# Low parts of the memory weight tiles: from GpSimd to VectorE, with the forget gate's products later

### What is the reference?

```python
def second_block(x, mem, ...):
    x = x + _hybrid_mixer(_rmsnorm(x, g_mix), w_in, b_forget, ...)
    x = x + _memory_cross_attention(_rmsnorm(x, g_mem_q), _rmsnorm(mem, g_mem_kv), w_q_mem, w_kv_mem, w_o_mem)
    ...
def _hybrid_mixer(h, w_in, b_forget, ...):
    proj = h @ w_in
    qa, ka, va, qb, kb, vb, fl, ga, gb = jnp.split(proj, IN_OFFSETS, axis=-1)
    log_f = jax.nn.log_sigmoid(fl + b_forget)
    cum = jnp.cumsum(log_f, axis=1).transpose(0, 2, 1)
    ...
def _memory_cross_attention(h, mem_n, w_q, w_kv, w_o):
    k, v = jnp.split(mem_n @ w_kv, 2, axis=-1)
    ...
```

### What does the change do?

GpSimd's loop over the 16 low parts is taken out. VectorE makes them, at stated places among the residual's last tiles, the norm's blocks and the forget gate's steps. ScalarE's high parts 9 to 13 stand at other blocks of the norm, and TensorE's forget products stand later among the weight tiles.

```diff
@@ GpSimd
-            def kv_low(j):
-                t = T_KV + j
-                hi, lo = KV_PLACE[KV_SLOT[j]]
-                pool.wait_ge(S["w_hi"], t + 1)
-                nc.gpsimd.tensor_tensor(lo, raw[:, t % 2, :, :], hi.bitcast(F), ALU.subtract).then_inc(S["w_split"], 1)
-            for j in range(16):
-                kv_low(j)
@@ ScalarE
-            norm_hi("x1", {2: [lambda: kv_high(9), lambda: keys_hi(1)],
-                           3: [lambda: values_raw(1), lambda: kv_high(10)], 4: [lambda: kv_high(11)],
-                           5: [lambda: values_hi(1)], 6: [lambda: kv_high(12)],
-                           7: [lambda: keys_hi(2), lambda: kv_high(13)]})
+            norm_hi("x1", {1: [lambda: kv_high(9)], 2: [lambda: kv_high(10), lambda: keys_hi(1)],
+                           3: [lambda: kv_high(11)], 4: [lambda: values_raw(1), lambda: kv_high(12)],
+                           5: [lambda: values_hi(1)], 7: [lambda: keys_hi(2), lambda: kv_high(13)]})
@@ VectorE
-            residual_pair("out", T_OUT, True, "x1", 3)
+            def kv_low(j):
+                t = T_KV + j
+                hi, lo = KV_PLACE[KV_SLOT[j]]
+                dve.wait_ge(S["w_hi"], t + 1)
+                nc.vector.tensor_tensor(lo, raw[:, t % 2, :, :], hi.bitcast(F), ALU.subtract).then_inc(S["w_split"], 1)
+            kv_low(0)
+            residual_tile("out", T_OUT, True, 0, 3)
+            kv_low(1)
+            add_square("out", "x1", 0, 3)
+            kv_low(2)
+            residual_tile("out", T_OUT, True, 1, 3)
+            add_square("out", "x1", 1, 3)
+            kv_low(3)
+            kv_low(4)
             dve.wait_ge(S["fl_in"], 32)
             nc.vector.memset(wfl_both[:, :, 8:32].bitcast(F), 0.0).then_inc(S["fl_z"], 1)
+            kv_low(5)
             norm_rstd("x1")
+            kv_low(6)
             dve.wait_ge(S["fl_exp"], 1)
             nc.vector.tensor_tensor(wfl_both[:, :, 32:40], wfl[:, :, :], wfl_both[:, :, 0:8].bitcast(F), ALU.subtract
                                     ).then_inc(S["fl_z"], 1)
-            norm_scale("x1")
+            kv_low(7)
+            norm_scale("x1", meanwhile={1: [lambda: kv_low(8)], 2: [lambda: kv_low(9)], 3: [lambda: kv_low(10)],
+                                        4: [lambda: kv_low(11)], 5: [lambda: kv_low(12)], 7: [lambda: kv_low(13)]})
+            kv_low(14)
...
                                            op0=ALU.mult, op1=ALU.max).then_inc(S["fl_z"], 1)
+            kv_low(15)
             dve.wait_ge(S["fl_exp"], 4)
@@ TensorE
             keys(1, 1)
             values(1, 0)
+            values(1, 1)
             forget(0)
-            values(1, 1)
+            keys(2, 0)
             forget(1)
-            keys(2, 0)
             forget(2)
+            values_turned(1)
+            keys(2, 1)
             forget(3)
-            values_turned(1)
             forget(4)
-            keys(2, 1)
+            values(2, 0)
             forget(5)
-            values(2, 0)
+            values(2, 1)
             forget(6)
-            values(2, 1)
             forget(7).then_inc(S["fl_proj"], 1)
             keys(3, 0)
```

### What does the profiler show before the change?

How to read it: one execution, slowest core, us unless ns; L and a number is a source line. 1 busy time by engine, 2 the same in 40 slices (tenths; PEclk the granted TensorE clock), 3 DMA queues, 4 the chain that set the end, 5 groups by cost and what they waited for, 6 DMA issues and landing times.

```text
span 1198.3 us, 14520 instructions; the slowest of 8 cores (1187.8 to 1198.3 us)
## 1 busy us (share of the span) xinstructions
PE 1137.0 (95%) x5900; PEld 929.4 (78%) x5900; DVE 691.2 (58%) x918; ACT 534.2 (45%) x751; POOL 239.2 (20%) x122
## 2 busy tenths in 40 slices
PE   6967999999999999999999988999999999989898
PEld 1356888888888888888878887887778787767786
DVE  1655875285636764486574547534441425888887
ACT  2440544344432443244532344444344435878664
POOL 0203412241214221341122354000010120001210
PEclk9997999999999999999999999999999999999999
DMA  9986401431132303231233343612130228996893
GB/s 269 260 133 207 109 24 38 167 93 36 36 133 82 89 18 118 76 110 32 74 113 117 100 130 97 244 36 106 36 123 1 106 71 261 317 347 231 297 338 140
DMA packets 30770, 159.21 MB, mean 133 GB/s; under 512 B 4968, under 2 KB 5096, under 8 KB 19056
## 3 DMA queue, kind: packets, MB, share of 16 engines
q1 hardware_dynamic: 24656, 130.36, 34.6%
q10 hardware_dynamic: 6048, 27.92, 7.5%
HBM read 148.79 MB, written 4.23 MB: 128 GB/s over the span
## 4 chain that ended last, share of the span: by engine, by line
PE 76%; DVE 9%; DMA 9%; ACT 3%; issue 1%; POOL 1%; SPq 1%; ACTq 0%; DVEq 0%
PE ps L2239 11%; PE ps L2241 11%; PE ps L2240 11%; DMA raw<-in_w_stream_dram 4%; DMA ada<-in_w_ada_dram 4%; PE ps L2891 3%; PE ps L2896 3%; PE ps L2886 3%; PE ps L2519 3%; PE ps L2254 3%; PE ps L2256 3%; PE ps L2258 3%; PE ps L2496 3%; PE ps L2676 2%; PE ps L2678 2%; PE ps L2677 2%
## 5 line engine op out<-in xcount | busy, mean ns | idle before, releaser
L2239 PE MATMUL ps<-act_hi,w_hi 128*128 128x512 f32 x480 | 191.3, 399 | 18.0 <-POOL w_lo L584 17.3
L2241 PE MATMUL ps<-act_hi,w_lo 128*128 128x512 f32 x480 | 188.5, 393 | 0.0
L2240 PE MATMUL ps<-act_lo,w_hi 128*128 128x512 f32 x480 | 188.0, 392 | 0.0
L582 POOL CAST w_hi<-raw 128x1024 fp32r<-128x1024 f32 x39 | 42.8, 1097 | 435.5 <-PE ps L2241 154.0
L2239 PEld LDWEIGHTS ps<-act_hi,w_hi 128*128 128x128 f32 x480 | 90.7, 189 | 35.7 <-POOL w_lo L584 17.7
L2241 PEld LDWEIGHTS ps<-act_hi,w_lo 128*128 128x128 f32 x480 | 90.5, 189 | 20.2
L2240 PEld LDWEIGHTS ps<-act_lo,w_hi 128*128 128x128 f32 x480 | 90.7, 189 | 16.3
L584 POOL TENSOR_TENSOR w_lo<-raw,w_hi 128x1024 fp32r<-128x1024 f32 x39 | 99.3, 2546 | 3.1
L863 ACT ACTIVATE pt_hi<-ps 128x640 fp32r<-128x640 f32 (+1 forms) x64 | 43.5, 680 | 123.9 <-PE ps L2496 123.9
L1727 DVE TENSOR_TENSOR pt_lo<-ps,pt_hi 128x640 fp32r<-128x640 f32 (+1 forms) x64 | 50.5, 789 | 82.0 <-ACT pt_hi L863 81.9
L637 POOL TENSOR_TENSOR bias<-bias,mask 128x1024 f32<-128x1024 f32 x8 | 18.9, 2386 | 218.2 <-DMA mask<-in_mask_t_dram 139.8
(11 more groups left out here) (474 smaller groups left out, 2692.3 us busy)
## 6 DMA issues: line engine op xcount, KB each, us to landing
act<-in_own_halves_dram SPq DMA_DIRECT2D x54, 1024.0 KB, 9.9
raw<-in_w_stream_dram SPq DMA_DIRECT2D x56, 512.0 KB, 3.8
ada<-in_w_ada_dram SPq DMA_DIRECT2D x4, 2048.0 KB, 28.9
rope_sb<-in_rope_dram ACTq DMA_DIRECT2D x4, 1024.0 KB, 5.2
stage<-in_x_t_dram ACTq DMA_DIRECT2D x8, 512.0 KB, 4.1
wa<-in_kv_halves_dram SPq DMA_DIRECT2D x4, 1024.0 KB, 8.8
qw<-in_q_halves_dram SPq DMA_DIRECT2D x4, 1024.0 KB, 7.0
wb<-in_kv_halves_dram SPq DMA_DIRECT2D x4, 1024.0 KB, 7.5
```

Source lines behind the costliest of these rows:

```text
L2239: nc.tensor.matmul(out, wh, xh, start=start, stop=False, skip_group_check=onto)
L2240: nc.tensor.matmul(out, wh, xl, start=False, stop=False, skip_group_check=onto)
L2241: return nc.tensor.matmul(out, wl, xh, start=False, stop=stop, skip_group_check=onto)
```

### How long did it take before?

| | |
|---|---|
| median of three runs | 1205.09 us |
| the profiled execution's own time | 1200.12 us |
| span of its slowest core | 1198.3 us (the others 1187.8 to 1198.3) |
| TensorE matmul busy | 1137.0 us, 95% of the span |
| VectorE busy | 691.2 us, 58% |
| ScalarE busy | 534.2 us, 45% |
| GpSimd busy | 239.2 us, 20% |
| mean granted TensorE clock, by core | 0.983 to 0.990 |

### What was predicted before the run?

TensorE sets the end but starves on the load loop through GpSimd's low parts. From 1200 to 1205 us, 3.5 us ahead of the norm, about nothing in its blocks and 2.5 us for forget products and clock give 1197 us, range 1189 to 1207.

### What happened to the run time?

The edit saved 0.53% of the run time.

The kernel became faster by half a per cent: a ratio of 0.9947 to the kernel before, 95% interval 0.9925 to 0.9968, with medians of 1195.3 against 1202.9 us over eight runs each. The profiled execution took 1192.73 us, with spans of 1184.1 to 1190.9 us (1187.8 to 1198.3 before). Executions that a lower granted clock on some cores made clearly longer are left out of the ratios, which are thus not quotients of the medians, and for the same reason the profiled execution of the experiment with doubled low parts (0.951 to 0.956 on cores 4 to 7) is read on cores 0 to 3 alone.

A forecast was written before the change was run, and what follows sets the result against it.

The forecast's parts named there:

- The two engines slow each other: In the norm, VectorE's subtract takes 2250 ns beside busy GpSimd, 1216 ns without; a moved low part was taken as 1.2 us.
- What TensorE waits for: Between 680 and 760 us TensorE starves, 6.7 us idle, on a loop of weight-tile loads and GpSimd's low parts.
- Ahead of the norm, 3.5 us: Three low parts of the load loop each lose 1.2 us, 3.6 in all; the norm starts some 3.5 us earlier.
- The eight blocks take as long as before: In the norm VectorE gets about 1.2 us more per block, its own low part falls from 2.25 to 1.2 us.
- The later forget products, with the clock, 2.5 us: During the norm TensorE does weight tiles instead of waiting, and the clock stays up: about 2.5 us gained.
- The way to the other side: In the norm, VectorE's low parts awaiting loads hold the next block: 1.5 us for each of eight, less 3.6; 1211 us.

The follow-up runs named there:

- the experiment with doubled low parts: Changed kernel with each of VectorE's 16 low parts preceded by the same subtract into a spare place; 1.0031 (0.9984 to 1.0078) of the kernel before.

### Why was the prediction right in its sum, and which of its terms were not?

The time was forecast at 1197 us, 6 us below the level before, and came at 1195.3 us: a ratio of 0.9947 (0.9925 to 0.9968). The sum was 3.5 us ahead of the norm, nothing in its eight blocks, and 2.5 us for the later forget products. Measured were 1.7 us ahead of the norm and 4.6 us in the blocks, and the 2.5 us can't be found as a term of its own. That the misses cancel to 6.3 us is luck.

**Main cause.** Two things together made the gain: the low parts on VectorE, and orders of work in which TensorE and VectorE don't wait for each other. Between the residual's last tile and the forget gate's running sum the work got 6.3 us shorter (67.24 to 60.94 us, mean of eight cores), the whole of the measured 6.4 us. With the new orders of TensorE and ScalarE alone, and GpSimd's low parts, that stretch was already 3.6 us shorter, though the time, 0.9983 (0.9955 to 1.0010), can't be told from no change. The engine brings the other 2.7 us: VectorE makes a low part in 1.22 us where GpSimd took 2.4 us, and GpSimd's idleness takes the norm's own low part from 2250 to 1219 ns. But this part exists only where TensorE need not wait for itself through VectorE. With the old order of forget products alone put back, the kernel took 1.0041 of the time before. With that old order, and low and high part 13 moved behind the norm, it took 0.9958.

**The two engines slow each other: right.** The prediction read a subtract of 2250 ns against 1216 ns as contention with GpSimd. With GpSimd adding into a spare place beside the changed kernel, the norm's low part went from 1219 back to 1916 ns on average and the kernel to 1.0072. The Trainium skill, page "SBUF — State Buffer", section "SBUF: two separate sides", says that VectorE and GpSimd share a pair of ports as an exclusive lock held for a whole instruction, which a VectorE instruction with two SBUF inputs takes against a GpSimd instruction that reads SBUF. The trace agrees with that rule: the subtract of two SBUF tiles ended 1.09 us after GpSimd's addition, and the scaling with an input in PSUM stayed at 1270 ns. The kernel before shows it by itself: of the norm's low parts on core 0, the one at 722.52 us took 1.22 us, with GpSimd idle, and the next took 2.62 us beside GpSimd.

```profile
722.52 1.22 DVE L1421 TENSOR_TENSOR act_lo<-stage,act_hi 128x1024 fp32r<-128x1024 f32 x1
...
726.64 2.62 DVE L1421 TENSOR_TENSOR act_lo<-stage,act_hi 128x1024 fp32r<-128x1024 f32 x1 [1.58 <-ACT act_hi L674]
```

```profile
725.74 5.78 POOL L629 TENSOR_TENSOR w<-raw,w 128x1024 fp32r<-128x1024 f32 x2 [5.53 <-ACT w L961]
```

**What TensorE waits for: half right.** The prediction had TensorE starve on the loop of loads and low parts. The chain of waits before does go over that loop up to the norm's first low part. But between 700 and 755 us TensorE itself, on core 0, waited for no weight tile: 7.1 us went to the norm's low parts, for the forget products. The loop reaches it through ScalarE, which makes high part 8 ahead of the norm's first block.

```profile
PE ps L2615 <- DVE act_lo L1421: 6.1, 4, 3.4
PE ps L2613 <- DVE act_lo L1421: 1.0, 1, 1.0
```

**Ahead of the norm, 3.5 us: mis-sized, 1.7 us.** Three links of the load loop were to lose 1.2 us each. On core 0 high part 8, which ends that loop, did start 4.05 us earlier (712.93 to 708.88 us). VectorE then makes low part 8 and scales a second block before it takes the first block's low part, so that came only 2.7 us earlier on core 0, and 1.7 us on the mean of the cores.

**The eight blocks take as long as before: the step that failed.** From the start of the first block's low part to the end of the last they fell from 30.03 to 25.45 us. The prediction set 1.2 us more per block, for a weight tile's low part, against 1.0 us less for the norm's own. But only five of the weight tiles' low parts lie between these two points, not eight, so VectorE's work there fell by 3.3 us instead of rising. And the prediction left VectorE's waits out, which fell by 1.3 us. Means of the eight cores, in us:

| kernel | VectorE at work in the blocks | VectorE waiting there |
|---|---|---|
| before | 25.66 | 4.37 |
| after | 22.37 | 3.08 |
| after, with the old forget order | 22.37 | 6.96 |
| before, with the new orders alone | 24.47 | 2.30 |

With VectorE's low parts the work is the same in either order, and the order sets the waiting. In the kernel before, VectorE waited there for ScalarE's high parts of the norm, and ScalarE, in its own order, stood behind two waits for TensorE (4.21 and 3.81 us on core 0), the second for the place of weight tile 13:

```profile
724.11 0.60 ACT L988 ACTIVATE vkraw<-ps 128x512 f32<-128x512 f32 x1 [4.21 <-PE ps L2241]
...
741.09 1.06 ACT L961 ACTIVATE w<-raw 128x1024 fp32r<-128x1024 f32 x1 [3.81 <-PE ps L2241]
```

```profile
743.13 2.61 DVE L1421 TENSOR_TENSOR act_lo<-stage,act_hi 128x1024 fp32r<-128x1024 f32 x1 [3.70 <-ACT act_hi L674]
```

**The later forget products, with the clock, 2.5 us: right in kind, mis-sized, and not a term to be added.** TensorE's waits for the forget products on core 0 fell from 7.1 us to 1.8 us, and to 0.5 us with the new orders alone. With GpSimd's low parts the new orders of TensorE and ScalarE shorten the stretch by 3.6 us; with VectorE's, TensorE's order is worth 69.17 - 60.94 = 8.2 us, and 1.0041 against 0.9947 in time, 11 us. It is what the engine's gain hangs on. What ScalarE's new order does by itself was not tried. The clock did stay up: over 690 to 750 us the cores were granted 0.94 to 0.97 before and 1.00 after, but with the new orders alone 0.94 to 1.00. What that alone is worth was not tried.

**The way to the other side was real.** The prediction said that VectorE, working in order, would hold the norm's next block at a low part that waits for its load. With the old forget order that is what made the kernel slower, except that the wait was not for the load but for a place that TensorE had still to free: VectorE stood 6.53 us ahead of one low part, and TensorE 4.79 us for the block behind it. In the change itself the same wait of VectorE is 2.75 us.

### What carries over to other kernels?

When work moves to an engine that does other steps in order, list for each piece what it waits for, and follow that back: if it is a place that TensorE frees, TensorE must do the freeing tile ahead of anything that needs the steps behind the piece. Such a move and the reordering that goes with it aren't two terms of a sum; here the engine with the old order of forget products was worth +0.41%, the orders alone -0.17% (not clear of nothing) and both together -0.53%. And when adding up an engine's work between two points, count the pieces that lie between them, and write its waiting as a term of its own: here five low parts lay there, not eight, and the order alone moved the waiting between 6.96 and 3.08 us.

### What did the runs show of the hardware?

Small instructions pay for the contention too, and by more than their size. In the kernel before, VectorE's subtract of 128x64 for the forget weights took 2.42 us beside a low part of GpSimd that began just ahead of it; in the kernel after, with GpSimd idle, it took 218 ns. A profile counts such a wait as busy time of VectorE. VectorE's piece, GpSimd's two about it, and the group of the kernel after (700 to 720 us), all on core 0:

```profile
705.50 2.42 DVE L1833 TENSOR_TENSOR wfl_both<-wfl,wfl_both 128x64 fp32r<-128x64 f32 x1 [2.46 <-ACT wfl_both L1002]
```

```profile
702.73 2.39 POOL L629 TENSOR_TENSOR w<-raw,w 128x1024 fp32r<-128x1024 f32 x1 [2.64 <-ACT w L961]
705.39 2.44 POOL L629 TENSOR_TENSOR w<-raw,w 128x1024 fp32r<-128x1024 f32 x1 [0.28 <-ACT w L961]
```

```profile
L1840 DVE TENSOR_TENSOR wfl_both<-wfl,wfl_both 128x64 fp32r<-128x64 f32 x1 | 0.2, 218 | 0.0
```

GpSimd's part ended at 705.39 + 2.44 = 707.83 us, and VectorE's at 707.92 us.
